# A gate projection moved from a dense stage into the steps of the windowed attention

### What is the reference?

```python
h = _rmsnorm(x, norm_g)                      # (B, S, 2048)
proj = h @ w_in                              # split into heads and gates
...                                          # group a: compressed, selected and window attention, o_a
y_a = o_a.reshape(B, S, 1024) * jax.nn.silu(za)
qb = _rope(...)                              # group b: 16 heads of 64, 2 KV heads
o_b = _banded_attention(qb, _rope(kb), vb, window=128, sink=sinks)
y_b = o_b.reshape(B, S, 1024) * jax.nn.silu(zb)
x = x + jnp.concatenate([y_a, y_b], -1) @ w_out
return _rmsnorm(x, final_g)
```

### Which lines change?

The gate ZB0 no longer has a dense stage. Its 16 blocks stand behind those of ZA1 in the second segment of `merge`, which begins two steps later; the load of ZB1's weights is issued ahead of the eighteenth block of that segment.

```diff
     h = len(BSTEP) // 2
     merge(o, BSTEP, [(2, h - 1, [(QB1, t) for t in range(NT)], {}),
-                     (h, len(BSTEP) - 1, [(ZA1, t) for t in range(NT)], {0: [("load", "w_zb0")]})], LB)
-    o.add("load", "w_zb1")
-    for t in range(NT):
-        o.dense(ZB0, t)
+                     (h + LB, len(BSTEP) - 1, [(ZA1, t) for t in range(NT)] + [(ZB0, t) for t in range(NT)],
+                       {0: [("load", "w_zb0")], 17: [("load", "w_zb1")]})], LB)
     o.add("load", "wo3")
     for t in range(NT):
         o.dense(ZB1, t)
```

### What does the profiler show before the change?

The page is one execution under the profiler, slowest core; times in us unless marked ns, Lnnn a source line. Parts: engine busy times, 40 slices in busy tenths (PEclk is TensorE's granted clock), DMA queues, the critical chain, the costliest instruction groups (busy, mean ns, idle before and its releaser), DMA issues.

```text
span 1412.1 us, 28828 instructions; the slowest of 8 cores (1404.8 to 1412.1 us)
## 1 busy us (share of the span) xinstructions
PE 1267.8 (90%) x8691; PEld 688.0 (49%) x8854; DVE 652.0 (46%) x1553; ACT 597.8 (42%) x1104; POOL 237.2 (17%) x562
## 2 busy tenths in 40 slices
PE   2699999889699898797979999999989999999997
PEld 1355556445355455564545544554444444444443
DVE  1435543475645545664452254665553332443433
ACT  2557421456455556574656612445552232111111
POOL 0000000242212213331121001335350010000000
PEclk9899999999899999998989999999999999999999
DMA  7838084400020003000300032203005286434332
GB/s 171 210 104 213 28 143 78 86 13 20 12 46 13 13 7 62 13 14 11 61 1 2 1 70 38 45 7 61 2 1 120 44 136 149 165 134 179 138 131 89
DMA packets 37584, 99.97 MB, mean 71 GB/s; under 512 B 12480, under 2 KB 27200, under 8 KB 27584
## 3 DMA queue, kind: packets, MB, share of 16 engines
q0 software_dynamic: 10992, 36.93, 15.2%
q1 hardware_dynamic: 26448, 61.19, 13.0%
HBM read 118.26 MB, written 16.78 MB: 96 GB/s over the span
## 4 chain that ended last, share of the span: by engine, by line
PE 78%; DVE 8%; issue 5%; DMA 4%; ACT 3%; DVEq 1%; POOL 0%; ACTq 0%; SPq 0%; POOLq 0%
PE bk L850 26%; PE pvt L1035 16%; PE sc L850 15%; PE pvt L936 5%; PE sc L910 5%; PE sc L913 3%; PE bk L860 2%; DMA KV<-x 2%; ACT px L1139 2%; DMA R<-w_big 1%; DVE U L1273 1%; PE pvt L875 1%; PE pvt L980 1%; PE pvt L832 1%; PE pvt L962 1%
## 5 line engine op out<-in xcount | busy, mean ns | idle before, releaser
L850 PE MATMUL bk<-R,HT 128*128 128x512 bf16 (+1 forms) x1892 | 482.9, 372 | 17.7 <-DMA R<-w_big 8.2
L1139 ACT ACTIVATE px<-sc 128x512 bf16<-128x512 f32 (+4 forms) x576 | 278.8, 499 | 185.3 <-PE sc L913 83.0
L850 PEld LDWEIGHTS bk<-R,HT 128*128 128x128 bf16 x1968 | 184.4, 99 | 186.6 <-issue 44.6
L850 PE MATMUL sc<-R,HT 128*128 128x512 bf16 x824 | 191.9, 385 | 2.0 <-issue 0.9
L936 PE MATMUL pvt<-KV,px 128*128 128x129 bf16 x1648 | 184.9, 224 | 6.7 <-DVE U L1258 3.8
L910 PE MATMUL sc<-QYA,KV 128*128 128x512 bf16 (+3 forms) x515 | 170.5, 332 | 18.5 <-ACT px L1139 17.3
L936 PEld LDWEIGHTS pvt<-KV,px 128*128 128x128 bf16 x1648 | 131.2, 99 | 86.9 <-issue 15.1
L806 POOL TENSOR_SCALAR_AFFINE_SELECT px<-px 128x128 bf16<-128x128 bf16 x256 | 83.1, 331 | 284.3 <-ACT px L1139 281.3
L850 PEld LDWEIGHTS sc<-R,HT 128*128 128x128 bf16 x848 | 82.1, 99 | 91.8 <-issue 6.4
L860 PE MATMUL bk<-ident_s,kr 128*128 128x128 bf16 x636 | 65.0, 221 | 37.9 <-DVE kr L1201 26.0
L1191 DVE TENSOR_TENSOR ta<-bk,rt 128x512 f32<-128x512 f32 (+2 forms) x80 | 44.5, 556 | 107.9 <-PE bk L850 106.3
(11 more groups left out here) (154 smaller groups left out, 1501.7 us busy)
## 6 DMA issues: line engine op xcount, KB each, us to landing
R<-w_big POOLq DMA_DIRECT2D x20, 1024.0 KB, 13.8
KV<-x SPq DMA_DIRECT2D x19, 1024.0 KB, 4.9
R<-x SPq DMA_DIRECT2D x8, 1024.0 KB, 4.8
out<-KV SPq DMA_DIRECT2D x8, 1024.0 KB, 3.9
out<-R SPq DMA_DIRECT2D x8, 1024.0 KB, 3.8
rt<-ropeA SPq DMA_DIRECT2D x64, 96.0 KB, 2.9
HT<-w_out POOLq DMA_DIRECT2D x6, 1024.0 KB, 12.1
QYA<-x SPq DMA_DIRECT2D x5, 1024.0 KB, 7.0
```

What stands on the lines that cost most here:

```text
L850: i = e.matmul(p.BK[b.bank][:, 0:b.w], lhsT=p.HT[:, kc, b.tt * 128:(b.tt + 1) * 128], rhs=w_[:, kc, :], start=(kc == 0), stop=(kc == 15))
L1139: e.activation(out=p.PX[s.f % NPX][0:rows, s.lo:s.hi], in_=p.BK[s.f % 2][0:rows, s.lo:s.hi], func=ACTF.Exp, scale=1.0 / math.sqrt(128.0)). ...
```

### How long did it take before?

| | us |
|---|---|
| time, median of 3 runs | 1413.25 (1411.91 to 1414.4) |
| the profiled execution's own time | 1413.11 |
| its span (core 6, the slowest) | 1412.1 |
| TensorE (PE) busy, share of the span | 1267.8, 90% |
| VectorE (DVE) busy | 652.0, 46% |
| ScalarE (ACT) busy | 597.8, 42% |
| GpSimd (POOL) busy | 237.2, 17% |
| PE's share of the chain that ended last | 78% |

### What happened to the run time?

Change in run time: +0.19%.

The changed kernel takes 1415.28 us (median of 20 runs) against 1412.31 us of the kernel before, timed beside it on the same chips: ratio 1.0019, 95% interval 1.0012 to 1.0026, so 2 to 3 us are lost. A few executions of every kernel, in which the cores of one die ran at a lower clock and took several per cent longer, are left out of the ratios. The profiled execution is as slow: span 1414.1 us against 1412.1.

A forecast was written before the change was run, and what follows sets the result against it. TensorE, with its in-order queue, was taken to set the time. A gain of 9.1 us against costs of 10.4 us (6.9, 2.5 and 1.0) gave +1.3 us, put at 1414.7 us, range 1411 to 1418.

The forecast's parts named there:

- within 0.2%: Predicted outcome for the whole kernel: time within 0.2% of the kernel before, chance 0.58.
- the gain: After the last ZA1 matmul: 7.6 us of waits and lowered clock, plus 1.5 us in the first ZB0 block, go: 9.1 us.
- the slow blocks: In the flush, 13 blocks on two banks each wait 0.53 us for ScalarE's copy out of the same bank: 6.9 us.
- the front: At the start of the half, the first two steps lose their filler: 1.0 us lost.
- the last turn: At the flush's end, the last block is turned at once and TensorE waits for ScalarE and VectorE: 2.5 us.
- the lowered clock: After the last turn's stall, the clock should not fall; if it does, another 1.5 to 2 us are lost.
- The way named to the other side: Flush hides the copy, runs at 3.7 us a block: 6.9 us stay a gain, 1407.7 us; faster by over 0.2%: 0.10.

The follow-up runs named there:

- two banks: The kernel before, with only its dense ZB0 stage on banks 2 and 7 in turn, each block transposed after 12 matmuls of the next: 1424.38 us, ratio 1.0092.
- three banks: As the kernel before with its ZB0 stage on two banks, but blocks take banks 2, 7 and 0 in turn: 1424.95 and 1426.47 us.
- turn after 14: As the kernel before with its ZB0 stage on two banks, but blocks transposed after 14 instead of 12 matmuls of the next: 1424.9 us, ratio 1.0098.

### Why was the prediction right, and where it was not?

**The outcome.** The change made the kernel 0.2% slower (ratio 1.0019, interval 1.0012 to 1.0026). Main cause: only 300 of the 512 matmuls fit between the steps, and the other 212 run in a flush (the leftover blocks, back to back at the end of the segment) that lost what the filled steps had freed. Its blocks cost 4.15 us instead of 3.68, because each is turned only 12 matmuls after it ended, sooner than tanh and VectorE have finished it: twelve of them took 50.1 us where the dense stage takes 44.1, 6.0 us lost, and 0.84 and 2.90 us are waited before the first and the last turn, 9.7 us in all. With the filled steps kept and the remaining 14 blocks as a dense stage on three banks, turned two blocks later, the kernel took 1407.7 us, ratio 0.9973. With the kernel before kept and nothing but its ZB0 stage run in the manner of the flush, it took 1424.38 us, ratio 1.0092. The change is the sum of a good half and a bad half.

**The forecast** was 1414.7 us against 1413.25 (+1.4), range 1411 to 1418; measured 1415.28 against 1412.31 (+3.0; by the ratio +2.7). The side and the range held; the chance of "within 0.2%" got the most weight, and the ratio of 1.0019 lies there by a hair. That the sum of +1.3 came near is partly luck: the gain was put 1 us too high, the slow blocks 0.9 and the front 0.4 to 1.0 too high, while a wait of 0.84 us had no term, the last turn was 0.4 too cheap and the lowered clock stood outside the sum.

**The freed time: right in kind, 1 us too large.** The prediction read 11.2 us of bare steps with 3.6 us of work and a first dense block 1.5 us slow, 9.1 us in all. It had miscounted the work: the stretch holds eight value groups and five score groups beside four transposes, 4.6 us, so that 6.6 and 1.5, 8.1 us, could be freed. Those stretches are absent after the change, and the last two value groups take 0.65 us. The kernel with the dense remainder shows 3.8 us of it on the clock; it pays 3.5 us of waits at its last steps and 1.5 us of lowered clock at its first two dense blocks.

**The slower flushed block: size nearly right, mechanism wrong.** The prediction had 0.53 us a block, from a wait for ScalarE's copy out of the bank that the next block but one wants to write; it was 0.47, and twelve blocks pay it, not thirteen: 6.0 us (with some longer ones) against 6.9. But the copy isn't what binds. With the blocks on three banks, where no block waits for a copy, they still took 4.15 us each. The loop is that of the turn: from the moment a block's last matmul has taken its 0.22 us on TensorE 3.07 us pass until its transposes start (tanh 0.60, two operations of VectorE of 0.69, and the hand-overs), and the next block's last matmul is through 1.08 us after their start, four transposes (0.22) and four matmuls (0.86) later. 3.07 and 1.08 make the 4.15. The prediction had this chain before its eyes, took it as 2.5 us from the block's end to the end of VectorE's last operation, and charged it for the last turn alone. Twelve matmuls take 2.6 us, so with 2.5 the other turns would be covered; the hand-over back to TensorE was missing. The copy has a loop of its own: with the turn moved to 14 matmuls the wait was for the copy, and a block took 4.34 us. The way named to the other side, a flush at 3.7 us a block, did not come.

**The turns: undersized.** The last turn was priced at 2.5 us and cost 2.90, for the same missing piece: VectorE ends at 1118.43 and the transposes start at 1118.79, 0.36 us later. The 0.84 us before the flush's first turn had no term in the sum. Issuing only the last turn two blocks later brought the kernel to 1411.56 us, ratio 0.9997, 3.1 us under the changed one by the two ratios.

**The two bare steps at the front: too dear.** The first two steps of the half without filler were priced at 1.0 us, without regard to the clock. In every kernel here the clock falls on every core at the start of this half, and stays low for about 3.4 us on some cores and 6.8 on others. With the segment started at the first step again the kernel took 1414.02 us, ratio 1.0012, and up to the end of the flush it was about 1.5 us faster on cores with the shorter stretch and 0.6 to 0.8 on cores with the longer one. Less one flushed block's wait (0.47) and the shorter wait of the first turn (by 0.4 and by 0.1 to 0.3 us), the bare steps cost 0.6 us on the first and about nothing on the second, where the low clock falls in part on the bare steps instead of on dense matmuls.

**The clock: the step that failed.** The prediction took one stretch of one core, 2.4 us of idle time in 16 at a granted clock of 1.00 ahead of the output stage, as evidence that a short isolated stall doesn't lower the clock, and put the fall at an "if". After the change three cores fell to the lower of the two levels (1.2 of 2.4 GHz) behind the 2.90 us stall (0.57 over the 4 us that follow) and lost 1.7 to 1.9 us there, and the other five fell at the start of the output stage and lost 1.5 to 1.8; before, one core did. In the mean of the eight cores of one profile of each kernel these dips are about half of the 2.8 us lost, and some 1.3 us are left for the path without them, what the prediction's sum gave. So the "if" came true on every core, at its own price of 1.5 to 2 us, and should have stood in the sum. It wasn't shown that the change causes the dips at the output stage. The Trainium skill, on the page "TensorE: Matmul & The Clock Gate" (section "What's actually happening"), says that the point at which the clock changes differs between runs of the same kernel, since the monitor has a phase of its own. The traces fit it: the same stall ahead of the output stage was followed by a dip on one core of eight before, five after, none with the dense remainder and eight with the last turn held back. The same page's section "A second HAM failure mode: psum-queue depth-cycling" reports that small idle times between groups on cycling banks make the clock swing. Here it doesn't: over 50 us of the flush, with an idle stretch of about half a microsecond in each block, the granted clock was 1.00.

**The loads.** That the first loads of x now come after the flush, beside the weights of the output stage, cost nothing: without a dip the time from the start of the output stage to the end is 231.1 us both before and after (230.9 on one core).

**Accounts.** -8.1 freed, +9.7 flush and +0.6 front make +2.2 on a core with the shorter stretch of low clock at the front; with the longer stretch the front costs nothing and the first turn waits 0.2 to 0.3 us less, about +1.4. The 1.3 us measured for the path are a mean over unlike cores: five had the longer stretch in the profile before, three in that of the changed kernel. With three in both it would be about 1.7 (an estimate from the means of the two kinds), against 1.9 from the terms. The freed time was read on one core only. What decides on which core the clock falls at the output stage stays open; no experiment here controls it.

### What carries over to other kernels?

Before work is moved into gaps, count how much of it fits (here 30 steps of 10 matmuls, not 512), and look at the form in which the remainder will run: a remainder whose results are taken up too early by the in-order engine can cost as much as the gaps were worth. Price the whole loop, both hand-overs included, against the work that covers it, and where two loops lie close together, as here the turn's and the copy's, expect little from mending one of them. And a stall of 2 to 3 us on TensorE has a second price, a lowered clock that some cores pay and others don't; one core's clean record is no evidence for the slowest of eight.

### What did the runs show of the hardware that wasn't expected?

The same stall has different sequels. In the output stage, which no experiment altered, the dip of 1.7 us appeared on 1 core before, on 5 after, and on 0, 0, 2, 1, 5 and 8 in the six experiments (dense remainder, two banks, three banks, turn after 14, earlier start, last turn held), although its instructions and the waits ahead of it (twice 1.15 us) are the same in all; only the work and the stalls before it were shifted in time. In the changed kernel, the three cores whose clock fell at the start of ZB1 were exactly those whose clock did not fall at the output stage, and also those on which it had stayed low longer at the front of the half. That is no rule: with the segment started earlier it fell at the end of the flush on the six cores with the shorter stretch, and three of them fell again at the output stage.

And two cores that run the same instructions need not be comparable. At the front of the half the clock stayed low for about 3.4 us on some cores and 6.8 on others of one execution, in every kernel, and before the change that alone made 1 to 2 us between cores (216.9 and 218.0 us up to the output stage, 215.7 on the core whose clock was also low for less time at the end of attention). The slowest core before had the longer stretch and the slowest after the shorter; set side by side, they credit the change with a recovered clock that is in part a difference between cores.
